# A two-layer decoder step: sampled requests' page transfers merged in pairs, their buffers laid out anew, and the steps of that stage reordered

**Profile.** The page is one execution under the profiler, slowest core; times in us unless marked ns, Lnnn a source line. Parts: engine busy times, 40 slices in busy tenths (PEclk is TensorE's granted clock), DMA queues, the critical chain, the costliest instruction groups (busy, mean ns, idle before and its releaser), DMA issues.

```text
span 917.5 us, 21370 instructions
## 1 busy us (share of the span) xinstructions
PE 897.4 (98%) x7904; PEld 837.4 (91%) x7904; DVE 648.2 (71%) x1449; ACT 454.4 (50%) x900; POOL 193.9 (21%) x321
## 2 busy tenths in 40 slices
PE   6999999999999999999999999999999999999997
PEld 6999998888887799999999999889888978999996
DVE  6999776687566467656769996586766565765664
ACT  6444665465543544335543447564654444443352
POOL 0200000348658300000000000013575771000000
PEclk9999999999999999999999999999999999999998
DMA  8752995736979973333675577865659799345321
GB/s 322 305 214 103 411 372 206 305 146 181 313 226 289 299 296 139 138 139 129 250 255 204 198 310 273 337 255 212 211 182 300 238 263 349 135 152 208 146 93 51
DMA packets 66359, 209.96 MB, mean 229 GB/s; under 512 B 12192, under 2 KB 49776, under 8 KB 56272
## 3 DMA queue, kind: packets, MB, share of 16 engines
q1 hardware_dynamic: 57200, 187.67, 55.9%
q0 software_dynamic: 8912, 20.92, 7.1%
q10 hardware_dynamic: 144, 0.01, 0.0%
HBM read 202.58 MB, written 41.36 MB: 266 GB/s over the span
## 4 chain that ended last, share of the span: by engine, by line
PE 89%; DVE 3%; issue 2%; ACT 2%; SPq 2%; DMA 1%; DVEq 0%; ACTq 0%
PE bank L1049 65%; PE bank L1309 8%; PE bank L1062 4%; SPq L873 2%; PE bank L1187 1%; PE bank L1179 1%; PE bank L1343 1%; PE bank L1216 1%; DMA x<-in_x 1%; PE bank L1229 1%; PE bank L1440 1%; PE bank L1242 1%; ACT paged_r L1575 1%; PE bank L1411 1%; DMA paged<-in_pool 0%
## 5 line engine op out<-in xcount | busy, mean ns | idle before, releaser
L1821 DVE TENSOR_TENSOR big_r<-big,paged_r 128x1024 fp32r<-128x1024 f32 (+1 forms) x160 | 194.7, 1221 | 73.9 <-ACT paged_r L1575 72.9
L1049 PE MATMUL bank<-xnT_high_r,paged_r 128*128 128x288 f32 x768 | 231.6, 302 | 0.0
L1049 PE MATMUL bank<-xnT_r,paged_r 128*128 128x288 f32 x704 | 207.7, 295 | 0.0
L1049 PE MATMUL bank<-xnT_high_r,big_r 128*128 128x288 f32 x704 | 207.2, 294 | 0.0
L1575 ACT ACTIVATE paged_r<-big 128x1024 fp32r<-128x1024 f32 (+1 forms) x160 | 166.8, 1049 | 4.9 <-DMA big<-in_w_feat 2.5
L1049 PE MATMUL bank<-short_r,big_r 128*128 128x288 f32 x568 | 167.5, 295 | 0.0
L1049 PEld LDWEIGHTS bank<-xnT_high_r,paged_r 128*128 128x128 f32 x768 | 144.0, 187 | 4.4 <-issue 2.0
L1049 PEld LDWEIGHTS bank<-xnT_high_r,big_r 128*128 128x128 f32 x704 | 132.5, 188 | 0.0
L1049 PEld LDWEIGHTS bank<-xnT_r,paged_r 128*128 128x128 f32 x704 | 132.3, 188 | 0.0
L1049 PE MATMUL bank<-short_r,paged_r 128*128 128x288 f32 x440 | 130.9, 298 | 1.2 <-DVE big_r L1821 1.0
L1049 PE MATMUL bank<-kvp_r,paged_r 128*128 128x288 f32 x440 | 130.4, 296 | 0.0
(11 more groups left out here) (352 smaller groups left out, 1805.6 us busy)
## 6 DMA issues: line engine op xcount, KB each, us to landing
big<-in_w_tok SPq DMA_DIRECT2D x13, 2048.0 KB, 9.5
big<-in_w_feat SPq DMA_DIRECT2D x12, 2048.0 KB, 8.6
big<-in_w_gate SPq DMA_DIRECT2D x10, 2048.0 KB, 8.6
out_kept_dil<-in_cache_dil SPq DMA_DIRECT2D x16, 1020.0 KB, 13.2
paged<-in_pool SPq DMA_DIRECT2D x218, 64.0 KB, 4.2
big<-in_w_up SPq DMA_DIRECT2D x12, 1024.0 KB, 8.8
paged<-in_pool POOLq DMA_DIRECT2D x166, 64.0 KB, 4.5
big<-in_kv_win SPq DMA_DIRECT2D x4, 2048.0 KB, 8.8
```

Of the source, the lines that this page charges most:

```text
L1049: last = mm(out, l, r, start=(c == 0 and i == 0), stop=(c == n - 1 and i == 2))
L1821: v.tensor_tensor(l_part[:, rest], full[:, rest], h_part[:, rest].bitcast(FP32), ALU.subtract)\
```

**Timings so far.**

- median of 3 runs: 920.24 us (919.05 to 921.16)
- profiled execution, its own time: 919.21 us
- its span in the trace: 917.5 us
- PE (TensorE matmul) busy: 897.4 us, 98%
- DVE (VectorE) busy: 648.2 us, 71%
- ACT (ScalarE) busy: 454.4 us, 50%
- mean granted TensorE clock: 0.996 of full

**Task.**

```python
def compress(k_raw, v_raw, pe_k, pe_v, wk1, wk2, wv1, wv2):
    idx = CMP_STRIDE * jnp.arange(n_cmp)[:, None] + jnp.arange(CMP_LEN)[None, :]
    def phi(rows, pe, w1, w2):
        blk = rows[:, idx] + pe[None, None, :, None, :]
        flat = jnp.moveaxis(blk, 3, 2).reshape(b, n_cmp, g, CMP_LEN * hd)
        return jax.nn.silu(flat @ w1) @ w2
    kc = rope(phi(k_raw, pe_k, wk1, wk2), end)
    vc = phi(v_raw, pe_v, wv1, wv2)
...
def nsa_core(q, q_pos, kc, vc, c_end, ks_blk, vs_blk, ov):
    s = jnp.einsum('bqgrd,bngd->bqgrn', q, kc) * SCALE
    p_cmp, _ = masked_softmax(s, valid_c, -1)
    o_cmp = jnp.einsum('bqgrn,bngd->bqgrd', p_cmp, vc)
    imp = jnp.einsum('bqgrn,nm->bqgm', p_cmp, ov)
    _, sel = lax.top_k(imp, min(SLC_TOP, n_slc))
    kg, vg = ks_blk[bi, gi, sel], vs_blk[bi, gi, sel]
    p_slc, _ = masked_softmax(einsum(q, kg) * SCALE, valid_s, (-2, -1))
    o_slc = jnp.einsum('bqgrnk,bqgnkd->bqgrd', p_slc, vg)
...
# cache_nsa_kv (DEPTH, N_PHYS, 128, 4, 2, 64): rows k_cmp, v_cmp, k_slc, v_slc of a page
# page_table   (8, 8): physical page of each request's past
```

**Change tried.** The raw key and value rows of a page, which lie side by side in memory, come by one transfer of 128 KB (1 KB per partition) in place of two of 64 KB. A raw-page buffer then holds both kinds of 16 pages (one bp: two requests) instead of one kind of all 32 pages of a half. The second half of the requests gets other buffers: big[0] for its first raw pages, and paged[0], as a fourth slot, for its cached values vA. Selected keys of half 0 go to big[2] once kA of half 1 is used, those of half 1 to paged[0]; selected values of half 0 go to long and x, those of half 1 to big[0]. The first half of the first gate's weights waits for the last piece; the second half is issued behind the last selected pages. Some steps of the sampled stage swap places, and GpSimd issues 4 instead of 8 of the first pages. The diff is cut to its core:

```diff
-POOL_PAGES_FIRST = 8
+POOL_PAGES_FIRST = 4
...
-        return [("hid",) + z, *between] + [("hpost",) + z[0:3]] * ends + begin() + [("htail",) + z[0:3]] * ends
+        hpost, htail, ahead = [("hpost",) + z[0:3]] * ends, [("htail",) + z[0:3]] * ends, begin()
+        if z[0:3] in ((0, 1, 1), (1, 0, 1)):
+            return [("hid",) + z, *between] + hpost + ahead[0:1] + htail + ahead[1:]
+        return [("hid",) + z, *between] + hpost + ahead + htail
...
-           [("sgateA", 0), ("sscore", 1, "d4")] + piece(("cmpt", 0), ("sscore", 1, "mix"), ("sturn", 0, "win")) + \
-           [("sexp", 1, "A")] + piece() + \
+           [("sgateA", 0)] + piece() + \
+           [("cmpt", 0), ("sscore", 1, "d4"), ("sscore", 1, "mix"), ("sturn", 0, "win"), ("sexp", 1, "A")] + piece() + \
            [("vc", 0), ("spv", 0, "win"), ("sturn", 1, "d4")] + piece() + \
            [("spv", 1, "d4"), ("sturn", 1, "mix"), ("imp", 0)] + piece() + \
-           [("impsum", 0), ("spv", 1, "mix"), ("sturn", 1, "anew")] + \
-           piece(("spv", 1, "anew"), ("soA", 1)) + piece() + [("kc", 1)] + \
+           [("impsum", 0), ("spv", 1, "mix"), ("sturn", 1, "anew")] + piece() + \
+           [("spv", 1, "anew"), ("soA", 1)] + piece() + [("kc", 1)] + \
            piece(("sgateA", 1), ("sscore", 1, "win")) + piece() + \
            [("sscore", 1, "cmp"), ("sexp", 1, "cmp"), ("sscore", 0, "slc0"), ("sscore", 0, "slc1"), ("sexp", 0, "slc")] + piece()
-    out += [("cmpt", 1), ("sturn", 0, "cnew"), ("sscore", 1, "new"), ("hpost", 1, 1, 1), ("htail", 1, 1, 1), ("sturn", 0, "slc0"), ("sexp", 1, "win"),
-            ("imp", 1), ("spv", 0, "cnew"), ("sturn", 0, "slc1"), ("vc", 1), ("impsum", 1)] + splits(("gate", 0, 0), 0) + \
-           [("sscore", 1, "slc0"), ("sscore", 1, "slc1")] + splits(("gate", 0, 0), 1) + [("sturn", 1, "win"), ("sexp", 1, "slc")] + \
+    first_round, first_split = splits(("gate", 0, 0), 0)
+    out += [("cmpt", 1), ("sturn", 0, "cnew"), ("sscore", 1, "new"), ("hpost", 1, 1, 1), ("imp", 1), ("htail", 1, 1, 1),
+            ("sturn", 0, "slc0"), ("sexp", 1, "win"), ("spv", 0, "cnew"), first_round, ("impsum", 1), ("sturn", 0, "slc1"), ("vc", 1),
+            first_split, ("srec", 1, "win"), ("sscore", 1, "slc0"), ("sscore", 1, "slc1")] + splits(("gate", 0, 0), 1) + \
+           [("sturn", 1, "win"), ("sexp", 1, "slc")] + \
...
-            if q < 2 and j == 1:
-                out += [("soC", 1)] if q == 0 else [("sgateC", 1), ("osplit", 2)]
+            if (q, j) == (0, 1):
+                out += [("soC", 1)]
+            if (q, j) == (2, 1):
+                out += [("sgateC", 1), ("osplit", 2)]
...
-    BIG = Ring(nc, "big", layered(big_keys), 3, by=16, free=False, first=2, given=[(0, ("tok", 0))], restart=True)
+    big_slot = {("kA", 1): 2, ("vA", 1): 3}
+    BIG = Ring(nc, "big", layered(big_keys), 4, by=16, free=False, given=[(0, ("tok", 0))], restart=True,
+               slots=lambda key: big_slot.get(key, (big_keys.index(key) + 2) % 3))
...
+        if k == ("vA", 1):
+            return paged[0][:, :]
...
-    page_keys = sum([both("cmp", which, hb) for hb in range(HB) for which in range(2)], []) + both("slc", 0, 1) + \
-        both("slc", 0, 0) + [("slc", 1, 1, 0)] + both("slc", 1, 0) + [("slc", 1, 1, 1)]
-    PAGE_PLACES = [paged[0], paged[1], big[0], long]
-    PAGE_SLOTS = {("cmp", 0, 0): 1, ("cmp", 1, 0): 0, ("cmp", 0, 1): 1, ("cmp", 1, 1): 0, ("slc", 0, 1): 2,
-                  ("slc", 0, 0): 1, ("slc", 1, 0): 0, ("slc", 1, 1): 3}
-    HALF = RB * PAGES // 2
+    page_keys = [("cmp", hb, bp) for hb in range(HB) for bp in range(2)] + [("slc", part, hb) for part in range(2) for hb in range(HB)]
+    CMP_PLACE = {(0, 0): (paged[1], paged_r[1]), (0, 1): (paged[0], paged_r[0]), (1, 0): (big[0], big_r[0]),
+                 (1, 1): (paged[1], paged_r[1])}
+    x_flat = x[:, :, :].rearrange("p k n -> p (k n)")
+    SLC_PLACE = {(0, 0): (big[2][:, 0:2048], big[2][:, 2048:4096]), (0, 1): (paged[0][:, 0:2048], paged[0][:, 2048:4096]),
+                 (1, 0): (long[:, 0:2048], x_flat[:, 0:2048]), (1, 1): (big[0][:, 0:2048], big[0][:, 2048:4096])}
 
     def page_share(key, z):
-        n = POOL_PAGES_FIRST if key[0:3] == ("cmp", 0, 0) else POOL_PAGES
-        return [i for i in range(HALF * key[3], HALF * (key[3] + 1)) if (i % 2 == 0 and i < 2 * n) == (z == 0)]
+        n, first = (RB * PAGES, POOL_PAGES) if key[0] == "slc" else (RB * PAGES // 2, POOL_PAGES_FIRST if key == ("cmp", 0, 0) else 8)
+        return [i for i in range(n) if (i % 2 == 0 and i < 2 * first) == (z == 0)]
...
-        low = piece_rows(paged_r[PAGE_SLOTS[("cmp", kind, hb)]], piece)
+        low = piece_rows(CMP_PLACE[hb, bp][1], piece)
...
-        rows = z[:, 2048 * bp:2048 * (bp + 1)].rearrange("p (m n) -> p m n", m=16)
-        return rows[:, :, 64 * lh:64 * (lh + 1)]
+        _, kind, _, lh = piece
+        rows = z[:, :].rearrange("p (m k n) -> p m k n", m=16, k=2)
+        return rows[:, :, kind, 64 * lh:64 * (lh + 1)]
...
+    def selected(part, hb, b):
+
+        z = SLC_PLACE[part, hb][b // 2]
+        return z[:, 1024 * (b % 2):1024 * (b % 2 + 1)].rearrange("p (g n) -> p g n", g=PAGES)
...
-        kind, which, hb, h = key
+        kind, z, last = key
         if kind == "cmp":
-            return PJ.is_full(("hid", hb, which, h), layer)
-        return O.is_full(("o", "s", hb), layer) if which else SC.is_full(("sscore", hb, "slc1"), layer)
+            return PJ.is_full(("hid", z, 1, last), layer)
+        return O.is_full(("o", "s", last), layer) if z else SC.is_full(("sscore", last, "slc1"), layer)
...
-        if kind == "cmp" and hb == 0:
-            queue.wait_ge(*big_used(Now.layer, split_keys[which - 2]))
-        elif key[0:3] == ("slc", 0, 1):
-            queue.wait_ge(*big_used(Now.layer, ("kA", 1)))
-        elif key[0:3] == ("slc", 1, 1):
-            queue.wait_ge(*PJ.is_full(("hid", 1, h, 1)))
-        else:
-            queue.wait_ge(*pages_used(*PG[z].before(key)))
+        layer = Now.layer
+        queue.wait_ge(*{("cmp", 0, 0): big_used(layer, split_keys[-2]), ("cmp", 0, 1): big_used(layer, split_keys[-1]),
+                        ("cmp", 1, 0): big_used(layer, ("kA", 0)), ("cmp", 1, 1): pages_used(layer, ("cmp", 0, 0)),
+                        ("slc", 0, 0): big_used(layer, ("kA", 1)), ("slc", 0, 1): big_used(layer, ("vA", 1)),
+                        ("slc", 1, 0): PJ.is_full(("hid", 1, 0, 1)), ("slc", 1, 1): pages_used(layer, ("cmp", 1, 0))}[key])
         for i in page_share(key, z):
-            b, g = divmod(i, PAGES)
-            src = a["pool"][Now.layer, bass.ds(numbers[hb][i], 1), :, which + 2 * (kind == "slc"), :]
-            queue.dma_start(pgb(key)[:, b, g, :], src.rearrange("a p n -> (a p) n")).then_inc(*PG[z].fill(key))
+            if key[0] == "cmp":
+                _, hb, bp = key
+                src = a["pool"][layer, bass.ds(numbers[hb][RB * PAGES // 2 * bp + i], 1), :, 0:2, :]
+                dst = CMP_PLACE[hb, bp][0][:, :].rearrange("p (m k n) -> p m k n", m=16, k=2)[:, i, :, :]
+                queue.dma_start(dst, src.rearrange("a p k n -> (a p) k n")).then_inc(*PG[z].fill(key))
+            else:
+                _, part, hb = key
+                src = a["pool"][layer, bass.ds(numbers[hb][i], 1), :, 2 + part, :]
+                queue.dma_start(selected(part, hb, i // PAGES)[:, i % PAGES, :], src.rearrange("a p n -> (a p) n"))\
+                    .then_inc(*PG[z].fill(key))
...
-                    at_key = {("vA", 0): both("cmp", 0, 0), ("kA", 1): both("cmp", 1, 0), ("vA", 1): both("cmp", 0, 1),
-                              ("win", 1): both("cmp", 1, 1),
-                              ("gate", 0, 0): both("slc", 0, 1) + both("slc", 0, 0) + [("slc", 1, 1, 0)],
-                              ("up", 0, 0): both("slc", 1, 0) + [("slc", 1, 1, 1)]}
+                    at_key = {("vA", 0): [("cmp", 0, 0), ("cmp", 0, 1)], ("kA", 1): [("cmp", 1, 0)], ("vA", 1): [("cmp", 1, 1)],
+                              ("win", 1): [("slc", 0, 0)], FIRST: [("slc", 0, 1), ("slc", 1, 0)], up_keys[0]: [("slc", 1, 1)]}
                     for page_key in at_key.get(key, []):
                         load_pages(sp, page_key, 1, numbers)
-                        if page_key == ("slc", 1, 0, 0):
-                            sp.dma_start(bigb(FIRST)[:, 2048:4096], a["w_gate"][layer, 0, 0][:, 2048:4096])\
-                                .then_inc(first_half_in[1], 16)
-                    if key == ("gate", 0, 0):
-                        sp.wait_ge(*pages_used(layer, ("slc", 0, 0, 1)))
+                    if key == up_keys[0]:
+                        sp.dma_start(bigb(FIRST)[:, 2048:4096], a["w_gate"][layer, 0, 0][:, 2048:4096])\
+                            .then_inc(first_half_in[1], 16)
+                    if key == ("vA", 0):
+                        sp.wait_ge(*PG[0].is_full(("cmp", 0, 1)))
+                    elif key == ("vA", 1):
```

(98 more changed lines are left out.)

**Forecast.** The prediction took TensorE to bound the kernel, with only 4.9 us idle in the sampled stage. It summed 920.2 - 3.0 (keys' wait and swapped steps) + 0.8 (first gate) = 918.0 us, range 915.5 to 921.5 us.

**Outcome.** Run time went up by 1.4%.

| | before | changed |
|---|---|---|
| median (us), 5 runs each | 919.05 (918.65 to 921.16) | 932.63 (928.58 to 934.83) |
| profiled execution / span (us) | 919.21 / 917.5 | 928.58 / 926.9 |
| TensorE busy (us) | 897.4 | 897.9 |
| mean granted TensorE clock | 0.996 | 0.992 |

The changed kernel is slower by 1.42%: ratio 1.0142, 95% interval 1.0126 to 1.0159, 13.6 us. The profiled execution is the fastest of the five, 9.4 us above that of the kernel before; the other four, of which no trace was taken, had a mean granted clock of 0.985 to 0.988.

What follows compares the result with a forecast made beforehand.

Steps and rivals of the forecast that it cites:

- The first gate: End of sampled stage: gate start near 310.5 us against 309.49, about even with earlier last piece; charged 0.8 us in all.
- the 1.2 us: End of sampled stage: TensorE's wait for selected keys before the last piece vanishes, about 1.2 us in each layer.
- 0.4 us: At the first gate: loss charged per layer, 0.8 us in all, though its start was called about even.
- The rounding of 1.06 us on ScalarE: At the first gate: rounding of its weights, mentioned as coming on top of the 310.5 us start, given no size there.
- the way to a slower kernel: Gate's half queues behind some thirty selected pages, lands 2.5 us later per layer, delays later matmuls: 923 us; chance of slower 0.18.
- The gain: Sampled stage: 2.4 us from the vanished wait for selected keys plus 0.3 us per layer from swapped vector steps, 3.0 us together.
- the earlier selected keys: Half 0's selected keys asked for some six pieces before scoring; wait vanishes, 1.2 us per layer, 2.4 us in all.
- the swapped steps: Sampled stage: swapped vector steps save 0.3 us more per layer.

Runs made afterwards that it cites:

- both new waits taken away: Changed kernel, third and fourth pieces reading the first set, last two big[0], gate's first half asked for early: 914.89 us, ratio 0.9954 to the kernel before.

**Why the prediction was wrong.**

The forecast was 918.0 us, slightly faster; the kernel took 932.6 us against 919.05 us before. The forecast worked out the change at the end of the sampled stage alone, where TensorE had waited for selected keys before. The loss arose at the stage's start.

- **Main cause, missed altogether: the second raw set is needed by the third piece, but may start only after the last feature projection.** The kernel compresses the raw pages of a half of the requests in eight pieces: keys of the first 16 pages, keys of the second 16, values of the first, values of the second, two pieces each. Before the change one early buffer held all keys and the other all values, so the buffer that comes free last (at 226 us) was needed first by the fifth piece. The change filled each with keys and values of 16 pages and kept the order of the pieces; the late buffer then holds keys that the third piece rounds. ScalarE stood 8.25 us for them. As it works in order, it held back a copy that TensorE was waiting for, and TensorE was idle 5.4 us in layer 0 and 5.1 us in layer 1. When the third and fourth pieces read the first buffer instead, the time fell from 932.6 to 921.0 us. When the kernel before was given that late start and a share of GpSimd in issuing these pages, and nothing else, it went from 919.1 to 930.0 us; in its profiled run about 1.5 of 11.3 us arose at the start of the kernel and have nothing to do with it.
- **The step that failed** was the silent one, that only the path through the selected pages and the gate would move, at the end of the stage. A wait at the stage's start was put at nothing, without a reason. The diff had the fact: the layout of the raw pages went from one kind of all pages to both kinds of half the pages, and the order of the pieces did not follow. In its place the runs showed 10.5 us of new waits there.
- **The clock adds to such a wait.** During the idle 5.4 us the granted clock fell from 1.00 to 0.50, from 2.4 to 1.2 GHz, and it was back at 1.00 only at 243 us, 4 us after the work had resumed; a piece of 24 matmuls took 3.95 us in place of 2.93. This agrees with the Trainium skill, TensorE: Matmul & The Clock Gate, section "Part 1: The HAM clock gate", which has the gate follow how busy the array has been of late, with these two levels. TensorE was busy 897.9 us here and 894.5 us with both new waits taken away, where the clock stayed at 1.00 until the last 8 us; that puts what the low clock cost in this run at some 3 us, an estimate, as the two kernels also differ otherwise. The five runs of the changed kernel spread from 928.6 us at a mean clock of 0.992 to 934.8 us at 0.985. No trace was taken of the slower ones, so that their extra time lies in longer stretches at the low clock is likely, not shown.
- **The first gate: its sum counted one gain twice and left out one term.** The forecast let the gate's weights be asked for at the end of the last piece, with 7.4 us to land, and reached a start of the gate near 310.5 us, then 309.3 us because the last piece would end 1.2 us earlier, against 309.49 us before. By these figures the 1.2 us are used up at the gate: each layer gains 0.2 us. But the forecast also booked the 1.2 us as a gain of their own and charged only 0.4 us against them. The rounding of 1.06 us on ScalarE, which it named, was left out of the sum; with it the gate starts some 0.9 us later than before in each layer, and its own figures speak for a slightly slower kernel. Measured: the half was asked for at 306.14 us and landed 6.93 us later, close to what was said. It did not land later for the selected pages ahead of it on the queue, which the forecast had named as the way to a slower kernel. The gate began 9.55 us behind the end of the last piece (306.07 to 315.62 us) where it had been 7.80 us (301.69 to 309.49 us), 1.8 us more in layer 0. TensorE's waits there were 2.9 and 1.8 us. With the third and fourth pieces reading the first buffer, asking for that half ahead of the last pieces (which then worked on other pages) brought a further 6.1 us, from 921.0 to 914.9 us; in part this is the clock, which had fallen behind both waits of 3.1 and 3.2 us that it took away. On the changed kernel as it stood the same edit brought only 2.4 us. The gate's second half then came late and made 4.1 us of new waits, and the profiled run also lost about 1.5 us at the kernel's start, where nothing was changed; how much each of them took from the gain is open.
- **The gain: right in sign, and larger than said.** The forecast had 3.0 us: 2.4 us from the earlier selected keys, read from the trace, and 0.6 us from the swapped steps, for which it gave no row. TensorE's idle time from 285 to 300 us went from 1.26 us to none, and with both new waits taken away the kernel was 4.3 us faster than before, ratio 0.9954 (0.9936 to 0.9973), though 2 us of other waits were left in it. How this divides among keys, merged transfers, swapped steps and the gate's earlier half was not measured; what the swapped steps alone bring, no run shows.
- **The transfers' size was no culprit.** With the raw pages in two transfers each and all else as in the changed kernel, the time rose to 941.7 us. What the merging saves is first of all issuing: 3.93 us in place of 9.06 us on SyncE's queue for one set. The DMA engines gain less. In the trace of the changed kernel a packet of 1,024 bytes on SyncE's queue took 50.3 ns on average and one of 512 bytes 30.5 ns, so that two small ones take a fifth longer than a large one; over the queue's 187.3 MB it is 54.3% of 926.9 us, 503 us, against 54.4% of 935.6 us, 509 us, with the raw pages at 512 bytes. The Trainium skill, DMA: Bandwidth & Descriptors, section "Specifications", puts the least transfer for full rate at 512 bytes. These packets of 512 bytes do not reach it, and the measurement decides.

**What to carry to other kernels.**

When a transfer is regrouped, list for each buffer when it may be filled and which step reads it first, before and after; one that now serves an earlier step is a new deadline, however far it lies from the part that the change is about. In an engine that works in order, a wait for data also holds back small copies that others need, so ask what stands behind each such wait. A gap of some 4 to 5 us on TensorE cost more than itself here, as the clock had to come back. And when a sum follows a chain to its end, a gain earlier in that chain is in it already and is not to be added again.

**What the runs showed of the hardware that was not expected.**

- The kernel before with one late start of 16 pages per layer had 7.7 us of TensorE waits behind it, and its profiled run was 11.3 us longer. About 1.5 us of that came from a stretch at a granted clock of 0.50 at the start of the kernel, from about 13.4 to 16.8 us, which the edit does not touch; the run with the gate's half asked for early had it too, the kernel before and the changed kernel did not. Of the other 9.8 us, some 2 us go beyond the waits, and in both layers the clock stood at 0.50 for about 3 us behind the gap.
- Whether a short gap is followed by a slow stretch varies. With the third and fourth pieces reading the first buffer, gaps of 3.1 and 3.2 us ahead of the gate were followed by some 3 and 6 us at 0.50, with TensorE busy. With the gate's half asked for early alone, a gap of 1.8 us near 326 us was followed by some 3 us at 0.50. In the changed kernel a gap of 2.85 us ahead of the gate was followed by a granted clock of 1.00 throughout.
